# Second expert product of a routed expert layer: expert weights or activations as the stationary operand

## The chip, the cores and the metric

The kernel runs on one core of one Trainium2 chip. The metric is the device time of one execution in microseconds; lower is better. TensorE (PE) multiplies a stationary tile of up to 128x128, loaded beforehand, with a moving operand of up to 512 columns, and adds the result into PSUM banks of 512 fp32 columns per partition. ScalarE (ACT) and VectorE (DVE) read PSUM and write SBUF; SyncE (SP) issues most DMAs.

## The reference, cut to what matters

Two blocks run one after the other on 256 tokens of width 1024. The second block has two layers; each mixes (attention in layer 0, a short gated convolution in layer 1) and then adds a routed expert network:

```python
def peer_ffn(xn, w_query, sub_keys, expert_u, expert_v):
    ...                                   # top 16 of 16384 experts for each of 8 heads: ids idx, gates g
    def expert_block(args):
        xc, ic, gc = args
        u = jnp.take(expert_u, ic, axis=0)
        a = jnp.einsum('td,thkd->thk', xc, u).astype(jnp.float32)
        w = (gc * jax.nn.gelu(a, approximate=False)).astype(xc.dtype)
        v = jnp.take(expert_v, ic, axis=0)
        return jnp.einsum('thk,thkd->td', w, v)
    ...

x = x + peer_ffn(h, peer_w_query[i], peer_sub_keys[i], peer_u[i], peer_v[i])
```

## The kernel before, in words

The kernel doesn't gather experts. It multiplies all tokens with all 16384 experts in a dense first product (`expert_u`), multiplies the Gelu with a dense gate that is zero for experts not chosen, and multiplies the result `w` with all of `expert_v` (16384 x 1024). Each expert matrix comes as 64 chunks of 1 MB a layer, two chunks (j = 0, 1) to a pair, and passes a ring of four slots: SP loads `raw` (L477) when the slot's former chunk is used up (`w_used`), ACT writes its rounded high half `w_hi` (L1408), DVE writes the rest `w_lo` over `raw` (L1954). Every fp32 product is the sum of three: high x high, low x high, high x low.

A chunk of `expert_v` holds 2 x 128 experts (e = 0, 1), each row with 1024 features. The activations of these experts are split in the same way into `w_split` [128 experts, j, high or low, e, 256 tokens]: the high half by ACT (L1890 for the first 32 chunks of a layer, kept in SBUF in `gate_a`; L1898 for the other 32, fetched back from DRAM into `act_in` and weighed with `gate_in` by DVE at L2628), the low half by DVE (L2612). On DVE the order of one chunk n is: weigh the next, low half of chunk n, then `w_lo` of chunk n + 2.

In the second product the activations stand. For each e, each block of 128 tokens (tb) and each half of the features (dh), a 128x128 tile of `w_split` is loaded and 512 columns of weights move, three times (L1347 high x high, L1349 high activations x low weights, L1350 low activations x high weights). The four `mz` banks gather tokens x features over all 64 chunks of a layer. At the end the result has tokens on partitions, but the residual stream `xT` has features there. So ACT copies the banks of tb = 0 (L1903) and DVE those of tb = 1 (L2643) to `y_tok`, PE transposes 16 tiles of 128x128 into the `pp` banks (L1360), and DVE adds them to `xT` in four steps of two feature tiles (L2647), each of which signals `x_done`.

In layer 0 the convolution follows. Its opening product (`behind_experts` in `raw_pair`, n = 8) is laid out in four groups by the pairs of feature tiles: a group waits for `x_done` and for the split input `xs` (ACT L1470 writes the high half, DVE L1974 in `raw_low` the rest), and PE puts the column sums for the norm (L553) between the groups. Ahead of the adds, DVE has the last `w_lo` split (of the convolution's second chunk) and `shift_columns` in its queue. In layer 1 the kernel ends: SP sends out four pairs of feature tiles (L534) as they are done.

The first block's feed-forward product and others use `tile_product` (L577, L579): weights stand, the high and low halves of 256 tokens move as 512 columns past the high weights, and the high half as 256 columns past the low weights. The first expert product (`up`, L1280 to L1282) writes the four `pp` banks, read by Gelu (`gelu_done`); the gates' one-hot products (L1323) write the `mz` banks, read by DVE (`g_used`) and ACT (`g_copied`). Two adds of DVE to `xT`, the second waiting for the first, stand in `add_to_x` (L2052, L2054).

Of the kernel before, what the change touches and what calls it, by code (L numbers as in the profile page):

```python
# [192 lines left out]
def build(nc, x, cols, const, pick, lvmask, rel, bucket, c_row, ada, ffn_in, ffn_down, attn, out_w, hgrn, swa, conv,  # L193
# [10 lines left out]
    with ExitStack() as ctx:  # L204
# [69 lines left out]
        y_tok = at("y_tok", [P, TB, D], F32, A)  # L274
# [144 lines left out]
        y_mm, y_cp, y_cp1 = sem("y_mm"), sem("y_cp"), sem("y_cp1")  # L419
# [120 lines left out]
        def _(pe):  # L540
# [746 lines left out]
            def peer(l, n):  # L1287
# [42 lines left out]
                pe.wait_ge(g_used, g0 + HALF_CHUNKS)  # L1330
                pe.wait_ge(g_copied, g0 + HALF_CHUNKS)
                for g in range(P // EXP_J):
                    q = 2 * l + g
                    ph = plan[("expert_v", q)]
                    for rp, pair, half, lap in pairs_of(pe, ph):
                        for j in range(2):
                            pe.wait_ge(lo_ready, 2 * pair + j + 1)
                            pe.wait_ge(ws_lo, EXP_J // 2 * q + 2 * rp + j + 1)
                            first = g == 0 and isinstance(rp, int) and rp == 0 and j == 0
                            for e in range(2):  # L1340
                                for tb in range(TB):
                                    for dh in range(2):
                                        a = e * D + dh * 512
                                        acc = mz[:, 2 * tb + dh]
                                        tok = slice(tb * P, (tb + 1) * P)
                                        wh, wl = w_hi[:, 2 * half + j, a:a + 512], w_lo[:, 2 * half + j, a:a + 512]
                                        mm(acc, w_split[:, j, 0, e, tok], wh, start=(first and e == 0), stop=False,  # L1347
                                           skip_group_check=True)
                                        mm(acc, w_split[:, j, 0, e, tok], wl, start=False, stop=False, skip_group_check=True)  # L1349
                                        last = mm(acc, w_split[:, j, 1, e, tok], wh, start=False, stop=False,  # L1350
                                                  skip_group_check=True)
                            last.then_inc(w_used, 1)

                flat = pp.rearrange("p a b n -> p (a b n)")
                for k in range(KD):
                    if k % 4 == 0:
                        pe.wait_ge(y_cp, 2 * l + k // 4 + 1)
                        pe.wait_ge(y_cp1, 2 * l + k // 4 + 1)
                    for tb in range(TB):
                        last = nc.tensor.transpose(flat[:, k * T + tb * P:k * T + (tb + 1) * P],  # L1360
                                                   y_tok[:, tb, k * P:(k + 1) * P], ident)
                    if k % 2:
                        last.then_inc(y_mm, 1)
# [28 lines left out]
        def _(act):  # L1392
# [440 lines left out]
            def peer(l, n):  # L1833
# [48 lines left out]
                for g in range(P // EXP_J):  # L1882
                    q = 2 * l + g
                    ph = plan[("expert_v", q)]
                    if g == 0:
                        act.wait_ge(g_used, HALF_CHUNKS * (l + 1))
                        for rp, pair, half, lap in pairs_of(act, ph):
                            for j in range(2):
                                act.wait_ge(w_used, 2 * pair + j - 1)
                                f(w_split[:, j, 0], gate_a[:, bass.ds(4 * rp + 2 * j, 2), :], ACT.Copy).then_inc(ws_hi, 1)  # L1890
                                split_next(ph, rp, pair, half, lap, j)
                    else:
                        for rp, pair, half, lap in each_pair(ph):
                            for j in range(2):
# [3 lines left out]
                                f(w_split[:, j, 0], src, ACT.Copy).then_inc(ws_hi, 1)  # L1898
                                split_next(ph, rp, pair, half, lap, j)
                ph = plan[("expert_v", 2 * l + 1)]  # L1900
                act.wait_ge(w_used, 2 * (ph.pair0 + ph.pairs))
                for dh in range(2):
# [1070 lines left out]
```

## Time and profile before

| | |
|---|---|
| median of 3 runs | 3020.96 us (3019.37 to 3028.45) |
| span of the profiled execution | 3026.7 us |
| PE busy | 2927.1 us, 97% |
| DVE, ACT, POOL busy | 72%, 45%, 19% |
| second expert product, layer 0 (first to last matmul start) | 1747.76 to 2103.20 us |
| second expert product, layer 1 | 2667.37 to 3019.35 us |

The times of a row are in us from the start of the span unless marked ns. PE rows are matmuls, PEld rows weight loads, which overlap matmuls; a matmul's own duration reaches beyond the start of the next one, so steps between starts are what adds up. In a table of stretches, PEclk is the granted clock of PE, 1.00 being full speed (2.4 GHz) and 0.50 half of it (1.2 GHz). "Idle before" names how long the engine stood still before an instruction, and what released it.

### The profile page before, as it was taken

How to read it: one execution, taken by the hardware profiler on the slowest of the kernel's cores; microseconds unless marked ns; L12 is line 12 of the kernel's file. 1: busy time of each engine (PE TensorE's matmuls, PEld its weight loads, DVE VectorE, ACT ScalarE, POOL GpSimd, SP SyncE). 2: the span in 40 equal slices, each digit the busy share in tenths (PEclk: the TensorE clock that was granted, in tenths of full speed). 3: DMA queues.
4: the chain of work that ended last, by engine and by line, in shares of the span. 5: the costliest groups of instructions: out<-in, count | busy, mean ns of one | idle time of the engine just before them, and what ended most of it. 6: DMA issues, size and time to landing. Idle time of an engine off the chain costs nothing.

```text
span 3026.7 us, 49552 instructions
## 1 busy us (share of the span) xinstructions
PE 2927.1 (97%) x19456; PEld 2652.4 (88%) x19456; DVE 2173.4 (72%) x3232; ACT 1353.5 (45%) x1497; POOL 560.4 (19%) x311
## 2 busy tenths in 40 slices
PE   5998899999999999999999999999999999999999
PEld 4888788888899888799999988788999999988887
DVE  7788678888875755669867755566769967755565
ACT  4444454454534544544444444444344444444443
POOL 2310313123030210018810000000008830000000
PEclk9999999999999999999999999999999999999999
DMA  7776147877733655145566756676445556755685
GB/s 295 282 275 240 70 164 278 286 257 268 272 137 112 237 170 179 56 168 182 182 207 230 242 193 222 238 279 218 171 178 181 182 202 235 241 196 208 248 287 201
DMA packets 147054, 640.73 MB, mean 212 GB/s; under 512 B 12456, under 2 KB 46416, under 8 KB 90464
## 3 DMA queue, kind: packets, MB, share of 16 engines
q1 hardware_dynamic: 127104, 568.02, 53.3%
q10 hardware_dynamic: 19808, 70.79, 6.3%
q8 instruction: 92, 1.51, 0.2%
q14 instruction: 50, 0.41, 0.0%
HBM read 604.14 MB, written 34.62 MB: 211 GB/s over the span
## 4 chain that ended last, share of the span: by engine, by line
PE 63%; DVE 2%; DMA 2%; ACT 1%; issue 1%; DVEq 0%; ACTq 0%
PE pp L1280 8%; PE pp L1281 8%; PE pp L1282 8%; PE mz L1347 7%; PE mz L1349 7%; PE mz L1350 7%; PE pp L577 5%; PE pp L579 2%; PE pp L588 2%; PE pp L590 2%; PE pp L589 2%; PE mz L1323 2%; DMA raw<-expert_v 1%; DVE w_lo L1954 1%; ACT w_hi L1408 1%
## 5 line engine op out<-in xcount | busy, mean ns | idle before, releaser
L1954 DVE TENSOR_TENSOR w_lo<-raw,w_hi 128x2048 fp32r<-128x2048 f32 (+1 forms) x416 | 911.5, 2191 | 434.1 <-ACT w_hi L1408 433.3
L1408 ACT ACTIVATE w_hi<-raw 128x2048 fp32r<-128x2048 f32 (+1 forms) x486 | 893.8, 1840 | 566.5 <-DMA raw<-expert_v 366.3
L1280 PE MATMUL pp<-hs,w_hi 128*128 128x256 f32 x2048 | 585.8, 286 | 0.0
L1281 PE MATMUL pp<-hs,w_hi 128*128 128x256 f32 x2048 | 580.3, 283 | 0.0
L1282 PE MATMUL pp<-hs,w_lo 128*128 128x256 f32 x2048 | 580.2, 283 | 0.0
L577 PE MATMUL pp<-hs,w_hi 128*128 128x512 f32 x1408 | 512.0, 407 | 24.4 <-POOL hs L2840 12.9
L2783 POOL TENSOR_TENSOR w_lo<-raw,w_hi 128x2048 fp32r<-128x2048 f32 x64 | 319.6, 5007 | 1021.1 <-ACT w_hi L1408 1021.1
L1347 PE MATMUL mz<-w_hi,w_split 128*128 128x512 f32 x1024 | 402.7, 393 | 8.8 <-DVE w_split L2612 8.6
L1349 PE MATMUL mz<-w_lo,w_split 128*128 128x512 f32 x1024 | 400.8, 391 | 0.0
L1350 PE MATMUL mz<-w_hi,w_split 128*128 128x512 f32 x1024 | 400.6, 391 | 0.0
L579 PE MATMUL pp<-hs,w_lo 128*128 128x256 f32 x1408 | 399.8, 284 | 0.0
L1281 PEld LDWEIGHTS pp<-hs,w_hi 128*128 128x128 f32 x2048 | 393.5, 192 | 0.0
L1282 PEld LDWEIGHTS pp<-hs,w_lo 128*128 128x128 f32 x2048 | 393.1, 192 | 0.0
L1280 PEld LDWEIGHTS pp<-hs,w_hi 128*128 128x128 f32 x2048 | 393.0, 192 | 0.0
L577 PEld LDWEIGHTS pp<-hs,w_hi 128*128 128x128 f32 x1408 | 270.3, 192 | 98.7 <-DVE w_lo L1954 11.4
L577 PE MATMUL pp<-us,w_hi 128*128 128x512 f32 x960 | 345.9, 403 | 8.8 <-DVE both L1968 4.2
L579 PEld LDWEIGHTS pp<-hs,w_lo 128*128 128x128 f32 x1408 | 271.9, 193 | 0.0
L579 PE MATMUL pp<-us,w_lo 128*128 128x256 f32 x960 | 270.1, 281 | 0.0
L588 PE MATMUL pp<-xs,w_hi 128*128 128x256 f32 (+1 forms) x864 | 248.3, 287 | 6.2 <-issue 2.7
L590 PE MATMUL pp<-xs,w_lo 128*128 128x256 f32 (+1 forms) x864 | 244.7, 283 | 0.0
L589 PE MATMUL pp<-xs,w_hi 128*128 128x256 f32 x864 | 244.3, 283 | 0.0
L1347 PEld LDWEIGHTS mz<-w_hi,w_split 128*128 128x128 f32 x1024 | 193.3, 189 | 54.8 <-issue 7.4
(328 smaller groups left out, 4148.3 us busy)
## 6 DMA issues: line engine op xcount, KB each, us to landing
raw<-expert_u SPq DMA_DIRECT2D x128, 1024.0 KB, 4.8
raw<-expert_v SPq DMA_DIRECT2D x128, 1024.0 KB, 4.8
raw<-ffn_in SPq DMA_DIRECT2D x88, 1024.0 KB, 4.9
ada_raw<-ada ACTq DMA_DIRECT2D x116, 512.0 KB, 5.3
raw<-ffn_down SPq DMA_DIRECT2D x64, 704.0 KB, 5.0
raw<-out_w SPq DMA_DIRECT2D x16, 1024.0 KB, 4.8
raw<-hgrn SPq DMA_DIRECT2D x16, 1024.0 KB, 4.8
raw<-query SPq DMA_DIRECT2D x16, 1024.0 KB, 4.8
```

What stands on the lines that cost most here:

```text
L577: mm(outp, w_hi[:, slot, a:a + P], rhs[:, k0 + k].rearrange("p a t -> p (a t)"), start=(k0 + k == 0), stop=False, skip_group_check=True)
L579: last = mm(outp[:, 0:T], w_lo[:, slot, a:a + P], rhs[:, k0 + k, 0, :], start=False, stop=(k0 + k == last_k), skip_group_check=True)
L588: mm(outp[:, 0:T + more], wh, x_[:, 0:T + more], start=(k == 0), stop=False, skip_group_check=True)
L1280: mm(dst, wh, hs[:, k, 0, :], start=(k == 0), stop=False, skip_group_check=True)
L1281: mm(dst, wh, hs[:, k, 1, :], start=False, stop=False, skip_group_check=True)
L1282: last = mm(dst, wl, hs[:, k, 0, :], start=False, stop=(k == KD - 1), skip_group_check=True)
L1347: mm(acc, w_split[:, j, 0, e, tok], wh, start=(first and e == 0), stop=False, skip_group_check=True)
L1349: mm(acc, w_split[:, j, 0, e, tok], wl, start=False, stop=False, skip_group_check=True)
L1350: last = mm(acc, w_split[:, j, 1, e, tok], wh, start=False, stop=False, skip_group_check=True)
L1408: f(w_hi[:, slot, 0:n], raw[:, slot, 0:n], ACT.Copy).then_inc(hi_ready, 1)
L1954: v.tensor_tensor(w_lo[:, slot, 0:n], raw[:, slot, 0:n], w_hi[:, slot, 0:n].bitcast(F32), ALU.subtract)\
L2783: g_.tensor_tensor(w_lo[:, slot], raw[:, slot], w_hi[:, slot].bitcast(F32), ALU.subtract)\
```

## The change

Operands are exchanged: a 128x128 tile of expert weights stands (128 experts x 128 features, tile k of 8), and the split activations of all 256 tokens move: 512 columns (high and low halves side by side) past the high weights, 256 columns (high half) past the low weights. The result comes out with features on partitions, high and low parts in the two halves of a bank. Eight banks are needed, so `bank_of(k)` takes the four `pp` banks for k = 0, 1, 4, 5 and the four `mz` banks for the others. `w_split` is now [j, e, high or low, tokens], so that the two halves lie side by side. The copies to `y_tok` (ACT and DVE) and the transposes are gone.

The first chunk (`down_first`) goes over the `pp` banks first, with a wait for the last Gelu, and waits for the gate banks' readers ahead of k = 2. The last chunk (`down_last`) goes by k with e inside, and signals after each two tiles. DVE adds the two halves of a bank pair to `xT` one after the other, the second waiting for the first (`y_half`), so there are eight adds in place of four.

```diff
+        def bank_of(k):
+            return (pp[:, k // 4, k % 2] if k % 4 < 2 else mz[:, 2 * (k // 4) + k % 2])
...
-                for g in range(P // EXP_J):
-                    q = 2 * l + g
-                    ph = plan[("expert_v", q)]
+                def down_tile(half, j, e, k, start):
+                    a = e * D + k * P
+                    acc = bank_of(k)
+                    mm(acc[:, 0:2 * T], w_hi[:, 2 * half + j, a:a + P], w_split[:, j, e].rearrange("p a t -> p (a t)"),
+                       start=start, stop=False, skip_group_check=True)
+                    return mm(acc[:, 0:T], w_lo[:, 2 * half + j, a:a + P], w_split[:, j, e, 0], start=False, stop=False,
+                              skip_group_check=True)
...
+                def down(ph, q):
                     for rp, pair, half, lap in pairs_of(pe, ph):
                         for j in range(2):
-                            pe.wait_ge(lo_ready, 2 * pair + j + 1)
-                            pe.wait_ge(ws_lo, EXP_J // 2 * q + 2 * rp + j + 1)
+                            down_waits(q, rp, pair, j)
                             for e in range(2):
-                                for tb in range(TB):
-                                    for dh in range(2):
...
-                                        mm(acc, w_split[:, j, 0, e, tok], wh, start=(first and e == 0), stop=False,
-                                           skip_group_check=True)
-                                        mm(acc, w_split[:, j, 0, e, tok], wl, start=False, stop=False, skip_group_check=True)
-                                        last = mm(acc, w_split[:, j, 1, e, tok], wh, start=False, stop=False,
-                                                  skip_group_check=True)
+                                for k in range(KD):
+                                    last = down_tile(half, j, e, k, False)
                             last.then_inc(w_used, 1)
-                flat = pp.rearrange("p a b n -> p (a b n)")
-                for k in range(KD):
-                    if k % 4 == 0:
-                        pe.wait_ge(y_cp, 2 * l + k // 4 + 1)
-                        pe.wait_ge(y_cp1, 2 * l + k // 4 + 1)
-                    for tb in range(TB):
-                        last = nc.tensor.transpose(...)
+                def down_first(ph, q):
+                    pair, half = ph.pair0, ph.pair0 % 2
+                    down_waits(q, 0, pair, 0)
+                    for e in range(2):
+                        for k in (0, 1, 4, 5, 2, 3, 6, 7):
+                            if e == 0 and k == 0:
+                                pe.wait_ge(gelu_done, HALF_CHUNKS * (2 * l + 2))
+                            if e == 0 and k == 2:
+                                pe.wait_ge(g_used, g0 + HALF_CHUNKS)
+                                pe.wait_ge(g_copied, g0 + HALF_CHUNKS)
+                            last = down_tile(half, 0, e, k, e == 0)
...
+                def down_last(ph, q):
...
+                    down_waits(q, ph.rp0, pair, 1)
+                    for k in range(KD):
+                        for e in range(2):
+                            last = down_tile(half, 1, e, k, False)
+                        if k % 2 and k < KD - 1:
+                            last.then_inc(y_mm, 1)
+                    last.then_inc(w_used, 1)
...
-                                f(w_split[:, j, 0], gate_a[:, bass.ds(4 * rp + 2 * j, 2), :], ACT.Copy).then_inc(ws_hi, 1)
+                                f(w_split[:, j, :, 0], gate_a[:, bass.ds(4 * rp + 2 * j, 2), :], ACT.Copy).then_inc(ws_hi, 1)
...
-                for dh in range(2):
-                    f(y_tok[:, 0, dh * 512:(dh + 1) * 512], mz[:, dh], ACT.Copy).then_inc(y_cp, 1)
...
-                dve.wait_ge(w_used, 2 * (ph.pair0 + ph.pairs))
-                for dh in range(2):
-                    v.tensor_copy(y_tok[:, 1, dh * 512:(dh + 1) * 512], mz[:, 2 + dh]).then_inc(y_cp1, 1)
                 for b in range(4):
-                    dve.wait_ge(y_mm, 4 * l + b + 1)
-                    xb_ = xT[:, 2 * b:2 * b + 2].rearrange("p k t -> p (k t)")
-                    v.tensor_tensor(xb_, xb_, pp[:, b // 2, b % 2], ALU.add).then_inc(x_done, 2)
+                    if b < 3:
+                        dve.wait_ge(y_mm, 3 * l + b + 1)
+                    else:
+                        dve.wait_ge(w_used, 2 * (ph.pair0 + ph.pairs))
+                    ps = pp[:, b // 2] if b % 2 == 0 else mz[:, b - 1:b + 1]
+                    xb_ = xT[:, 2 * b:2 * b + 2]
+                    v.tensor_tensor(xb_, xb_, ps[:, :, 0:T], ALU.add).then_inc(y_half, 1)
+                    dve.wait_ge(y_half, 4 * l + b + 1)
+                    v.tensor_tensor(xb_, xb_, ps[:, :, T:2 * T], ALU.add).then_inc(x_done, 2)
                     if b and l == 0:
                         raw_low(NORMS - 2, 2 * b - 2)
                         raw_low(NORMS - 2, 2 * b - 1)
```

## Rows read from the trace of the kernel before

**Rows 1.** The page, busy us (share of the span) and instructions of each engine.
```profile
PE 2927.1 (97%) x19456; PEld 2652.4 (88%) x19456; DVE 2173.4 (72%) x3232; ACT 1353.5 (45%) x1497; POOL 560.4 (19%) x311
```

**Rows 2.** The page, costliest groups: count, busy us, mean ns, idle before.
```profile
L1347 PE MATMUL mz<-w_hi,w_split 128*128 128x512 f32 x1024 | 402.7, 393 | 8.8 <-DVE w_split L2612 8.6
```

**Rows 3.** Timeline of PE, undisturbed part of layer 0's second product: start us, us.
```profile
1779.95 0.39 PE L1347 MATMUL mz<-w_hi,w_split 128*128 128x512 f32 x1
...
1799.67 0.39 PE L1347 MATMUL mz<-w_hi,w_split 128*128 128x512 f32 x1
```

**Rows 4.** Timeline of PE, a feed-forward product of the first block.
```profile
700.14 0.39 PE L577 MATMUL pp<-hs,w_hi 128*128 128x512 f32 x1
700.37 0.28 PE L579 MATMUL pp<-hs,w_lo 128*128 128x256 f32 x1
...
707.42 0.39 PE L577 MATMUL pp<-hs,w_hi 128*128 128x512 f32 x1
```

**Rows 5.** Timeline of PE: first, fifteenth and last matmul start of each layer.
```profile
1747.76 0.77 PE L1347 MATMUL mz<-w_hi,w_split 128*128 128x512 f32 x1 [2.88 <-DVE w_split L2612]
...
1753.87 0.40 PE L1350 MATMUL mz<-w_hi,w_split 128*128 128x512 f32 x1
...
2103.20 0.39 PE L1350 MATMUL mz<-w_hi,w_split 128*128 128x512 f32 x1
...
2667.37 0.47 PE L1347 MATMUL mz<-w_hi,w_split 128*128 128x512 f32 x1 [2.88 <-DVE w_split L2612]
...
2672.25 0.39 PE L1350 MATMUL mz<-w_hi,w_split 128*128 128x512 f32 x1
...
3019.35 0.39 PE L1350 MATMUL mz<-w_hi,w_split 128*128 128x512 f32 x1
```

**Rows 6.** Waits in both stages: us in total, times, longest (layer 0, layer 1).
```profile
PEld mz L1347 <- DVE w_split L2612: 4.5, 7, 1.3
...
PEld mz L1347 <- DVE w_split L2612: 2.5, 6, 0.8
```

**Rows 7.** Timeline of SP and PE around one late start in layer 0.
```profile
1897.79 5.79 SPq L477 DMA_DIRECT2D raw<-expert_v  x2
...
1908.96 0.50 PE L1347 MATMUL mz<-w_hi,w_split 128*128 128x512 f32 x1 [0.33 <-DVE w_split L2612]
```

**Rows 8.** Timeline of DVE and PE from layer 0's second product to the convolution.
```profile
2101.36 2.29 DVE L1954 TENSOR_TENSOR w_lo<-raw,w_hi 128x2048 fp32r<-128x2048 f32 x1 [4.72 <-ACT w_hi L1408]
2104.40 1.29 DVE L2643 COPY y_tok<-mz 128x512 f32<-128x512 f32 x2
2107.82 0.88 DVE L1974 SCALAR_TENSOR_TENSOR xs<-xT,a_mul,xs 128x256 fp32r<-128x256 f32 x2 [0.56 <-ACT xs L1470]
...
2108.85 0.36 PE L588 MATMUL pp<-xs,w_hi 128*128 128x256 f32 x1 [1.67 <-DVE xs L1974]
...
2110.43 0.36 PE L588 MATMUL pp<-xs,w_hi 128*128 128x256 f32 x1
```

**Rows 9.** Timeline of all engines at the kernel's end.
```profile
3019.77 1.29 DVE L2643 COPY y_tok<-mz 128x512 f32<-128x512 f32 x2 [9.39 <-PE mz L1350]
...
3021.35 2.48 DVE L2647 TENSOR_TENSOR xT<-xT,pp 128x512 f32<-128x512 f32 x4 [0.28 <-PE pp L1360]
3022.06 2.13 SPq L534 DMA_DIRECT2D out<-xT  x4
```

**Rows 10.** Timeline of DVE: two adds to xT, the second waiting for the first.
```profile
399.78 0.48 DVE L2052 SCALAR_TENSOR_TENSOR xT<-pp,a_gate,xT 128x256 f32<-128x256 f32 x1
400.29 0.48 DVE L2054 SCALAR_TENSOR_TENSOR xT<-pp,a_gate,xT 128x256 f32<-128x256 f32 x1
400.69 0.48 DVE L2052 SCALAR_TENSOR_TENSOR xT<-pp,a_gate,xT 128x256 f32<-128x256 f32 x1
```

**Rows 11.** Stretches: length, busy us (count) of PE, PEld, DVE, ACT, POOL; PEclk, DMA, GB/s.
```profile
2105.20:2107.20 2.00, 1.94 (x16) 1.73 (x16) 1.72 (x3) 1.46 (x3) 0.00 (x0) 1.00 0.75 319
...
2668.90:2672.00 3.10, 3.10 (x9) 2.33 (x8) 2.26 (x2) 1.66 (x1) 0.00 (x0) 0.50 1.03 412
```

More of the change, by code:

```diff
@@ L1335, in peer, with down_waits @@
+                def down_waits(q, rp, pair, j):
+                    pe.wait_ge(lo_ready, 2 * pair + j + 1)
+                    pe.wait_ge(ws_lo, EXP_J // 2 * q + 2 * rp + j + 1)
+                def down(ph, q):
                     for rp, pair, half, lap in pairs_of(pe, ph):
                         for j in range(2):
-                            pe.wait_ge(lo_ready, 2 * pair + j + 1)
-                            pe.wait_ge(ws_lo, EXP_J // 2 * q + 2 * rp + j + 1)
-                            first = g == 0 and isinstance(rp, int) and rp == 0 and j == 0
+                            down_waits(q, rp, pair, j)
@@ new lines, in down @@
+                            last.then_inc(w_used, 1)
+                def down_first(ph, q):
[10 more added lines that the diff above has]
+                    last.then_inc(w_used, 1)
+                    down_waits(q, 0, pair, 1)
+                    for e in range(2):
+                        for k in range(KD):
+                            last = down_tile(half, 1, e, k, False)
+                    last.then_inc(w_used, 1)
@@ new lines, in down_last @@
+                def down_last(ph, q):
+                    pair, half = ph.pair0, ph.pair0 % 2
+                    down_waits(q, ph.rp0, pair, 0)
+                    for e in range(2):
+                        for k in range(KD):
+                            last = down_tile(half, 0, e, k, False)
+                    last.then_inc(w_used, 1)
+                    down_waits(q, ph.rp0, pair, 1)
+                    for k in range(KD):
+                        for e in range(2):
+                            last = down_tile(half, 1, e, k, False)
+                        if k % 2 and k < KD - 1:
+                            last.then_inc(y_mm, 1)
+                    last.then_inc(w_used, 1)
@@ L1365, in _ @@
+                ph = plan[("expert_v", 2 * l)]
+                down_first(ph.part(0, 1), 2 * l)
+                down(ph.part(1, ph.pairs - 1), 2 * l)
+                ph = plan[("expert_v", 2 * l + 1)]
+                down(ph.part(0, ph.pairs - 1), 2 * l + 1)
+                down_last(ph.part(ph.pairs - 1, 1), 2 * l + 1)
             pe.wait_ge(ones_in, 16)
@@ L1897, in peer @@
                                 src = act_in[:, rp % RING, j].rearrange("p e u t -> p e (u t)")
[L1898 removed]
+                                f(w_split[:, j, :, 0], src, ACT.Copy).then_inc(ws_hi, 1)
                                 split_next(ph, rp, pair, half, lap, j)
[L1900 to L1903 removed]
             act.wait_ge(c_in, 16 * 2)
```

15 lines of the change are left out of this document (2 added, 13 removed).

## The prediction

> **What bounds the kernel now.** I read the busy shares first: PE is busy for 97% of the span, every other engine for 72% or less [rows 1]. So a stage is as long as PE's stream in it, plus PE's waits. The change lies in the second expert product of each layer (lines L1347, L1349, L1350). The grouped view says that each line issues 1024 matmuls of 512 columns [rows 2], and the lines are alike, so there are 3072 in two layers, 24 for one chunk (one 1 MB load), 128 chunks in all. The mean duration of a matmul (393 ns) is of no use here, because matmuls overlap; the step from one start to the next counts. In the undisturbed timeline 87 steps take 1799.67 - 1779.95 = 19.72 us, so 226.7 ns for 512 columns [rows 3]. A chunk takes 24 x 0.2267 = 5.44 us.
>
> Then I read what the stage loses beside that. From the first start to the last there are 1535 steps in each layer, 347.9 us at 226.7 ns; they take 355.44 us in layer 0 and 351.98 us in layer 1 [rows 5]. So 7.5 and 4.05 us are lost. The first 14 steps (3.17 us at full rate) take 6.11 and 4.88 us, at least partly at the low clock; that is 2.94 and 1.71 us. What is left, 4.6 and 2.3 us, is late starts in the body, 6.9 us together. PE's weight loads waited there for the activations' split 7 and 6 times [rows 6]. The stages are therefore bound by PE's column stream, with a thin loss from late data.
>
> **The change part by part.**
>
> **The products.** In the new order 16 weight tiles of a chunk each take one matmul of 512 columns and one of 256. That is 12288 columns, as before (24 x 512), but 32 matmuls in place of 24. A feed-forward product of the first block already issues this pair, L577 and L579, on the same kinds of tiles: from 700.14 to 707.42 there are 21 pairs, 346.7 ns each, split as about 230 + 120 [rows 4]. A chunk becomes 16 x 0.3467 = 5.547 us, 0.107 us more. The difference is a fixed share: 226.7 less half of it is 113 ns, the short matmul takes 120, so halving the columns doesn't halve the step. For 128 chunks: **+13.65 us**, all on PE's path. From below the price is nothing (if columns alone counted), from above I see no row over 346.7 for a full-rate pair.
>
> **Late starts.** A slower chunk gives loads more time. On VectorE the activations' low half of chunk n+1 is queued behind the weights' low half of chunk n+2, whose load is issued when chunk n-2 is used up. So the chain has two chunks, 10.88 us now. In one case it took from the issue at 1897.79 to PE's start at 1908.96, 11.17 us [rows 7]. Two longer chunks give 0.21 us more; with 13 waits [rows 6] that is **-2.8 us**. The bounds are 0 (loads slow down with the consumer) and -6.9 (no late start is left).
>
> **Opening of the stage.** The first matmul waits as before for the split; it was VectorE's w_split that ended the 2.88 us of idle [rows 5]. The added waits (last Gelu, gates copied) guard the pp and mz banks. They end before w_split does, because the split itself needs all gates used; PE's later instructions queue behind them at no cost. If this cover went, the copy of the gates would be the next release. The split's new layout changes strides only: 0. Both layers' low-clock openings stay.
>
> **The end of layer 1.** Now, from the last matmul's end (3019.35 + 0.39 = 3019.74) VectorE and ScalarE copy, PE transposes, and the fourth add ends at 3021.35 + 2.48 = 3023.83: 4.09 us [rows 5, 9]. All of it goes but the adds. In the new order the last chunk's second half of work is ordered by output tile, so two tiles are ready every 4 x 0.3467 = 1.39 us, the first three pairs before PE's end. Each pair needs two adds of 512 elements, the second waiting for the first. The existing twin, L2052 and L2054, has starts 0.51 us apart at 0.48 us duration, so the wait costs 0.03, and the next add follows 0.40 after [rows 10]. One add of 512 elements lasts 0.69 us at a step of 0.60 (two copies of that size 1.29, four adds 2.48 [rows 9]). That makes 0.69 + 0.03 + 0.61 = 1.33 us for a pair, just under 1.39, so VectorE keeps up. After PE's end there is 0.03 + 0.69 + 0.03 + 0.69 = 1.44 us. That saves 2.65. The output DMAs, four issued in 2.13 us now [rows 9], are spread; the last runs alone, which I estimate at 0.15. Together **-2.8 us**; bounds -2.0 (if VectorE falls behind by half a pair) and -3.2.
>
> **The end of layer 0.** Here VectorE isn't free when PE ends (2103.20 + 0.39 = 2103.59, call it E). It splits the next weights until 2101.36 + 2.29 = 2103.65, then shifts columns, and starts the copies at 2104.40 [rows 8], E + 0.8. That split hangs on a load issued two chunks before E, so it comes 0.2 us earlier against E: VectorE is free at E + 0.55. From there, pairs of adds (1.33) and low halves of the next input (0.44 each, two in 0.88 [rows 8]) alternate: three pairs of adds and four low halves, 5.75 us, end near E + 6.3. PE's second group of the convolution waits for that; now it starts at 2110.43, E + 6.84 [rows 8]. So **-0.45 us**. The adds have doubled, which eats most of what the copies and transposes give back; bounds -1.5 and +1.3 (the fourth pair of adds ends later than now; other PE work covers it unless the norm's sum is late).
>
> **The clock.** Between E and the convolution's start at 2108.85 PE now does nothing but the transposes, 1.94 us of 5.26; the granted clock is 1.00 during them, and matmuls of 256 columns last 0.36 us behind them as at full rate [rows 8, 11]. In the new order there is one idle stretch of about 4.2 us. After the idle 2.88 us at layer 1's opening the clock went to 0.50 (1.2 GHz) for 3.1 us [rows 11], 1.5 us after work came back. I take such a fall to be likelier than not. PE waits anyway until E + 6.3, so about half of that opening's 1.71 us or a little more is paid: **+1.2 us**, bounds 0 (as in the gap now) and +2.94 (layer 0's opening [rows 5]). The Trainium skill ("TensorE: Matmul & The Clock Gate", Part 4: PE-mode transpose) says that a transpose doesn't count as a busy PE in the same way. By that the gap before was idle in this sense too and still kept its clock, so the new one would, and the sum would be 1.2 us less, +7.6.
>
> **Sum.** 13.65 - 2.8 - 2.8 - 0.45 + 1.2 = +8.8 us. Against the profiled execution this is 3026.7 + 8.8 = 3035.5 us of span. That execution is 5.7 us longer than the median, so its late starts are at the high side; the change of 8.8 is applied to the median: 3020.96 + 8.8 = **3030 us**.
>
> **The rivals.**
> Late data doesn't yield: loads arrive as late as now, and the low clock costs the full 2.94. Then 13.65 - 2.8 - 0.45 + 2.94 = +13.3, 3034 us. For it: loads and fetches share the DMA queues. Against: the chain's budget is set by PE's own pace.
> Late data goes altogether and the clock holds: 13.65 - 6.9 - 2.8 - 0.45 = +3.5, 3024.5 us. For it: only 13 waits in 128 chunks, some 0.5 us each [rows 6].
> Columns alone set the time, so that equal columns cost the same: 0 - 2.8 - 2.8 - 0.45 = -6, 3015 us, not slower; together with no late start left and no drop at either opening it would even be measurably faster. It decides from a pair at 340 ns (1.5 x 226.7) on. Against it stand 21 pairs at 346.7 [rows 4]. The Trainium skill (same page, Part 2: Back-to-back issue gap) gives a fixed share of about 2.5 ns a matmul when warm. An estimate from it: 1024 more matmuls, 2.6 us, a sum of -2.3 and 3018.7 us. The trace disagrees with its step: 226.7 ns for 512 columns leaves some 13 ns.
> The pair doesn't reach its rate, because the accumulator bank now changes with every tile while L577 stays in one: 10 ns for each of 2048 pairs would be 20 us, 3050. Against: the old stream changes bank every third matmul, and its mean over 87 steps is 226.7 ns [rows 3].
>
> **How the numbers follow.** A measurement of this kernel tells about 0.3% (9.06 us) from no change. Forecast 0.62, with its own range 3026 to 3034, nearly half of it above the bound; late data as now 0.16; no late data 0.14; equal columns 0.05; slow pair 0.03. Slower by over 0.3%: 0.30 + 0.16 + 0.03, 0.49. Faster by over 0.3%: 0.03, from equal columns with openings undisturbed. Within: 0.32 + 0.14 + 0.02, 0.48. The range leaves out equal columns, the slow pair and the outer parts of the two middle rivals: 3023 to 3037. The likeliest time is at the bound itself; the sign, longer, is far surer than the size.
>
> **What would show it.** Pairs in the expert stage starting every 347 ns and chunks of 5.55 us; fewer waits for w_split; adds of the first three pairs before PE's end in layer 1, the last add 1.4 us after it; one idle stretch of about 4 us ahead of the convolution and a granted clock of 0.50 behind it. A pair near 340 ns, or stage lengths (first to last start) under 354 us, would make the forecast wrong downwards; steps over 350 ns upwards.

## The result and the profile after

The changed kernel takes 3039.61 us (median of 14 runs, 3024.66 to 3045.94), the kernel before 3023.92 us in the same measurement (14 runs, 3014.74 to 3034.96). The ratio is 1.0045 with an interval of 1.003 to 1.006, about +13.6 us (the two medians differ by 15.7): slower, and by more than the +8.8 us forecast. The time lies 2.6 us above the upper end of the range. The kernel before is itself 2.96 us above the 3020.96 of the three runs that the forecast rested on.

The profiled executions are 3037.1 us of span after and 3026.7 before, +10.4 us. Of that, -3.49 us arose ahead of the second expert products, where nothing was changed. -0.26 us lies between the parts that follow, nearly all of it because a stage's last matmul now lasts 0.28 us in place of 0.39. The parts that the change touches add up to +14.15 us: +8.16 in layer 0's stage, +6.83 in layer 1's, +2.15 from layer 0's stage into the convolution, -2.99 at the kernel's end.

The page after, busy shares and two of the four groups of the new lines (L1338 is the 512-column product, L1340 the 256-column one), answering to [rows 1, 2]:

```profile
PE 2941.2 (97%) x20448; PEld 2699.2 (89%) x20448; DVE 2174.8 (72%) x3236; ACT 1351.1 (44%) x1493; POOL 560.2 (18%) x311
...
L1338 PE MATMUL pp<-w_split,w_hi 128*128 128x512 f32 x1024 | 382.2, 397 | 8.4 <-DVE w_split L2643 8.4
...
L1340 PE MATMUL mz<-w_split,w_lo 128*128 128x256 f32 x1024 | 287.0, 280 | 0.0
```

PE stays the bound at 97%. It has 992 matmuls more (1024 in the products, less the 32 transposes).

The timeline of PE: first and last start of the stage in each layer, answering to [rows 5]:

```profile
1744.27 0.47 PE L1338 MATMUL pp<-w_split,w_hi 128*128 128x512 f32 x1 [2.83 <-DVE w_split L2643]
...
2107.87 0.28 PE L1340 MATMUL mz<-w_split,w_lo 128*128 128x256 f32 x1
...
2674.04 0.47 PE L1338 MATMUL pp<-w_split,w_hi 128*128 128x512 f32 x1 [2.83 <-DVE w_split L2643]
...
3032.85 0.28 PE L1340 MATMUL mz<-w_split,w_lo 128*128 128x256 f32 x1
```

The stages are 363.60 and 358.81 us long, where 1023 pairs of 346.7 ns and a last step of 0.23 us make 354.87. Layer 0 is 8.7 us over that, layer 1 only 3.9. Two undisturbed stretches of the same two lines show most of the difference. First, the table of stretches of 40 us, one in each layer (columns as in [rows 11]); then starts from the timeline, a little inside them:

```profile
1760.00:1800.00 40.00, 40.00 (x228) 34.70 (x227) 20.25 (x14) 17.04 (x14) 0.00 (x0) 1.00 0.56 185
2730.00:2770.00 40.00, 40.00 (x232) 35.29 (x231) 20.58 (x15) 17.28 (x15) 0.00 (x0) 1.00 0.54 184
```
```profile
1759.89 0.40 PE L1338 MATMUL pp<-w_split,w_hi 128*128 128x512 f32 x1
...
1799.81 0.40 PE L1338 MATMUL pp<-w_split,w_hi 128*128 128x512 f32 x1
...
2730.48 0.39 PE L1338 MATMUL mz<-w_split,w_hi 128*128 128x512 f32 x1
...
2769.65 0.39 PE L1338 MATMUL mz<-w_split,w_hi 128*128 128x512 f32 x1
```

Both stretches have the granted clock at 1.00, no idle time, and nearly the same DMA share. Yet the first has 228 matmuls in 40 us and the second 232. From 1759.89 to 1799.81 there are 113 pairs, 353.3 ns each; from 2730.48 to 2769.65 also 113, 346.6 ns each. **The same alternation of 512 and 256 columns runs at two rates**, and the forecast knew one. In what follows "fast rate" is 346.7 ns a pair and "second rate" 353.3 ns; a chunk of 16 pairs is 5.547 or 5.65 us. The steps in nanoseconds show where the second rate loses: it repeats after three pairs, two of some 350 ns (237 + 112, 233 + 117) and one of 361 (241 + 120); at the fast rate all pairs are alike (230 + 117). In this execution some 950 of layer 0's 1024 pairs are at the second rate and some 80 of layer 1's; that is about 6.4 and 0.6 us, 7.0 in all. The weight loads don't tell the rates apart: at both, each starts 1 to 6 ns after the start of a matmul.

It could have been seen before. This is another long stretch of the feed-forward lines of [rows 4], in the trace of the kernel before:

```profile
470.11 0.40 PE L577 MATMUL pp<-hs,w_hi 128*128 128x512 f32 x1
...
548.43 0.28 PE L579 MATMUL pp<-hs,w_lo 128*128 128x256 f32 x1
```

The start at 548.43 is that of the last short matmul; 221.5 pairs lie between, 353.6 ns each. The 21 pairs of [rows 4] stood in a stretch at the fast rate. That trace has four uninterrupted stretches of some 270 such pairs: two at the second rate (from 75 and from 453 us), two at the fast one (from 650 and from 1009 us).

**The end of layer 0.** VectorE, then PE, then the table of stretches (answering to [rows 8, 11]):

```profile
2107.08 0.69 DVE L2679 TENSOR_TENSOR xT<-xT,pp 128x512 f32<-128x512 f32 x1
2107.87 0.69 DVE L2681 TENSOR_TENSOR xT<-xT,pp 128x512 f32<-128x512 f32 x1
2108.47 0.68 DVE L2679 TENSOR_TENSOR xT<-xT,mz 128x512 f32<-128x512 f32 x1
...
2109.87 0.88 DVE L2005 SCALAR_TENSOR_TENSOR xs<-xT,a_mul,xs 128x256 fp32r<-128x256 f32 x2
```
```profile
2110.89 0.36 PE L591 MATMUL pp<-xs,w_hi 128*128 128x256 f32 x1 [2.74 <-DVE xs L2005]
...
2111.68 1.62 PE L556 MATMUL mz<-consts,sq 128*128 128x1 f32 x8
2113.16 0.56 PE L591 MATMUL pp<-xs,w_hi 128*128 128x256 f32 x1
2113.52 0.41 PE L592 MATMUL pp<-xs,w_hi 128*128 128x256 f32 x1
...
2133.01 0.36 PE L591 MATMUL pp<-xs,w_hi 128*128 128x256 f32 x1 [1.77 <-DVE pj L2024]
```
```profile
2111.80:2122.00 10.20, 10.20 (x50) 10.20 (x49) 6.38 (x10) 4.66 (x7) 0.00 (x0) 0.50 0.06 25
```

PE's last matmul ends at 2107.87 + 0.28 = 2108.15 (E). The adds begin at E - 1.07, because the last `w_lo` split ran earlier than I assumed, and PE idles 2.74 us, not some 4. So the convolution starts at E + 2.74 in place of E + 5.26, and its second group at E + 5.01 in place of E + 6.84. Then the granted clock is 0.50 for 10.2 us. The convolution reaches its next outside wait (for `pj`) after 22.12 us; before, the same work took 17.45 us, from 2108.85 [rows 8] to this line:

```profile
2126.30 0.36 PE L588 MATMUL pp<-xs,w_hi 128*128 128x256 f32 x1 [1.77 <-DVE pj L1993]
```

So 2.52 us are won, 4.67 lost.

**The end of the kernel**, VectorE and SP (answering to [rows 9]):

```profile
3028.93 0.69 DVE L2679 TENSOR_TENSOR xT<-xT,pp 128x512 f32<-128x512 f32 x1 [5.57 <-PE pp L1340]
3029.72 0.69 DVE L2681 TENSOR_TENSOR xT<-xT,pp 128x512 f32<-128x512 f32 x1
3030.36 0.69 DVE L2679 TENSOR_TENSOR xT<-xT,mz 128x512 f32<-128x512 f32 x1
...
3033.17 0.69 DVE L2679 TENSOR_TENSOR xT<-xT,mz 128x512 f32<-128x512 f32 x1
3033.96 0.69 DVE L2681 TENSOR_TENSOR xT<-xT,mz 128x512 f32<-128x512 f32 x1
...
3030.44 4.57 SPq L537 DMA_DIRECT2D out<-xT  x4
```

Three of four pairs of adds start before PE ends at 3033.13. The last add ends at 3034.65, PE's end + 1.52, and the span 2.45 us later (2.87 before). From PE's end to the span's end it is 3.97 us in place of 6.96.

### The profile page after: what moved, and what is told of

Read it like the earlier page. It is cut to its first block, busy times and chain, and to the rows that moved or that the text cites. A ratio compares the mean times of both kernels' runs of the same rounds, so it can differ in the third digit from the quotient of the medians.

```text
span 3037.1 us, 51508 instructions
## 1 busy us (share of the span) xinstructions
PE 2941.2 (97%) x20448; PEld 2699.2 (89%) x20448; DVE 2174.8 (72%) x3236; ACT 1351.1 (44%) x1493; POOL 560.2 (18%) x311
## 4 chain that ended last, share of the span: by engine, by line
PE 66%; DVE 2%; DMA 1%; ACT 1%; issue 1%; ACTq 0%; DVEq 0%
PE pp L1283 8%; PE pp L1284 8%; PE pp L1285 8%; PE pp L1338 7%; PE mz L1338 7%; PE pp L580 5%; PE pp L1340 4%; PE mz L1340 4%; PE pp L582 2%; PE pp L591 2%; PE pp L593 2%; PE pp L592 2%; PE mz L1326 2%; DMA raw<-expert_v 1%; PE mz L556 1%
## 5 line engine op out<-in xcount | busy, mean ns | idle before, releaser
L1338 PE MATMUL pp<-w_split,w_hi 128*128 128x512 f32 x1024 | 382.2, 397 | 8.4 <-DVE w_split L2643 8.4
L1338 PE MATMUL mz<-w_split,w_hi 128*128 128x512 f32 x1024 | 382.5, 397 | 0.0
L1340 PE MATMUL mz<-w_split,w_lo 128*128 128x256 f32 x1024 | 287.0, 280 | 0.0
L1340 PE MATMUL pp<-w_split,w_lo 128*128 128x256 f32 x1024 | 286.8, 280 | 0.0
```

The costliest lines, as they stand in the source:

```text
L1338: mm(acc[:, 0:2 * T], w_hi[:, 2 * half + j, a:a + P], w_split[:, j, e].rearrange("p a t -> p (a t)"), start=start, stop=False, skip_group_ ...
L1340: return mm(acc[:, 0:T], w_lo[:, 2 * half + j, a:a + P], w_split[:, j, e, 0], start=False, stop=False, skip_group_check=True)
```

## The experiments

The theory behind the first runs: the alternation has two steady rates, and waits or interruptions choose between them (A). The rival: the rate belongs to a place in the program or to what runs beside it there (B).

**e1_again**: the changed kernel once more, unaltered.

> The changed kernel, unaltered, for a second trace. In the first one the 512 + 256 pair of the expert stage kept 353.3 ns in layer 0 and 346.7 ns in layer 1, both at a granted clock of 1.00, and it went from one to the other only at a wait. Theory A (two steady rates of an alternating stream, drawn anew at every interruption): the same code shows another distribution over the two rates, stage lengths from first to last start between 356 and 366 us per layer, not the same split as before. Rival B (the rate belongs to the place in the program, for example to layer 0's buffers or its neighbours' traffic): layer 0 again 353.3 ns throughout, about 363.6 us, layer 1 again 346.7 ns, about 358.8 us.

3039.2 us. The table of stretches, at 20 us each in layer 0:

```profile
1760.00:1780.00 20.00, 20.00 (x115) 17.37 (x114) 10.23 (x8) 7.88 (x7) 0.00 (x0) 1.00 0.53 190
1800.00:1820.00 20.00, 20.00 (x117) 17.47 (x116) 9.95 (x8) 8.27 (x7) 0.00 (x0) 1.00 0.54 191
```

The second rate ends at a late start at 1791.48, and 5.55 us a chunk hold from there to the next one, at 1925.43; the stretch from 1800 is at the fast rate here and at the second in the other execution. Layer 1, nearly all fast there, has the second rate here in some 900 of its 1024 pairs. The stages are 362.62 and 362.35 us; the second rate costs 10.3 us. B falls: the same instructions at the same place have either rate. The part of A that the trace shows is where the rate changes. In the four profiles with this order in the stage's body (the change, this run, e7 and e8) it changes 14 times, each time at the head of a chunk that started late, once (the first profile, 2865.10) by only some 20 ns; some ten other late starts left it as it was.

**e2_grouped8 and e5_group2**: no strict alternation. For each group of tiles, first all 512-column products, then all 256-column ones (eight tiles, or two).

```diff
-                    mm(acc[:, 0:2 * T], w_hi[...], w_split[:, j, e]...)
-                    return mm(acc[:, 0:T], w_lo[...], w_split[:, j, e, 0], ...)
+                    for e, k in tiles:                     # 8 tiles, or 2
+                        mm(bank_of(k)[:, 0:2 * T], w_hi[...], w_split[:, j, e]...)
+                    for e, k in tiles:
+                        last = mm(bank_of(k)[:, 0:T], w_lo[...], w_split[:, j, e, 0], ...)
```

> The changed kernel with the order of matmuls altered: for each chunk and e first the eight of 512 columns, then the eight of 256, in place of alternating pairs (groups of four in the last chunk half). Same matmuls, same columns. Theory A: without alternation there is one rate, 226.7 and 120 ns, 346.7 ns for a tile everywhere, in both layers; stages of about 357 to 359 us each, the kernel some 5 to 10 us shorter than the changed one, ratio to the kernel before about 1.002, and less spread between runs. Rival B (place or traffic): layer 0 keeps some 353 ns a tile, ratio 1.0045. Rival C (changing the bank with every matmul is what costs): the bank changes with every matmul here, so it would be slower than the changed kernel.

> The changed kernel with groups of two: 512, 512, 256, 256 columns, and so on; so the width changes half as often as in pairs and four times as often as in groups of eight. Groups of eight took 349.2 ns a tile in every stretch, 20 ns over the plain sum for each round of long and short. If a round of width changes costs 20 ns wherever it stands, two tiles cost 20 more and a tile takes 356.7 ns, a chunk 5.71 us, 128 chunks 34 us over the kernel before less some 5, ratio about 1.009. If, as in the pairs, the alternation settles into one of two rates, a tile takes 346.7 in some stretches and some 353 in others, ratio 1.002 to 1.005. If it settles into the lower one always: 346.7, ratio about 1.001.

Eight tiles: 3034.99 us, ratio 1.0043 (1.0026 to 1.006). Two tiles: 3034.88 us, ratio 1.0048 (1.0034 to 1.0062). The timeline of PE with eight tiles, two starts of a group 15 groups apart, and then with two tiles, 64 groups apart:

```profile
1801.27 0.63 PE L1340 MATMUL pp<-w_split,w_hi 128*128 128x512 f32 x2
...
1843.17 0.63 PE L1340 MATMUL pp<-w_split,w_hi 128*128 128x512 f32 x2
```
```profile
1799.63 0.63 PE L1340 MATMUL pp<-w_split,w_hi 128*128 128x512 f32 x2
...
1844.21 0.63 PE L1340 MATMUL pp<-w_split,w_hi 128*128 128x512 f32 x2
```

Both orders have one rate in both layers: 41.90 / 120 = 349.2 ns a tile in groups of eight, 44.58 / 128 = 348.3 in groups of two. Grouping takes the two rates away, but ends between them. So the forecast for groups of eight (346.7 ns, a gain of 5 to 10 us) failed, and none of the three tile times forecast for groups of two came. Against the changed kernel's 1.0045 neither is a measurable gain. Groups of eight change the bank with every matmul and still take less than the second rate, so bank changes aren't its price.

**e3_three256**: the high product in two halves, so every matmul has 256 columns, 48 a chunk.

```diff
-                    mm(acc[:, 0:2 * T], w_hi[...], w_split[:, j, e]..., start=start, ...)
+                    mm(acc[:, 0:T], wh, w_split[:, j, e, 0], start=start, ...)
+                    mm(acc[:, T:2 * T], wh, w_split[:, j, e, 1], start=False, ...)
```

> The changed kernel with the 512-column matmul split into two of 256 columns, so that a tile takes three matmuls of 256: 48 a chunk in place of 32, the same 12288 columns, one width only. If each matmul has a fixed share of 13.3 ns beside its columns, a tile takes 3 x 120 = 360 ns without a second rate, a chunk 5.76 us, 0.32 us over the kernel before: 128 chunks make 41 us, less some 5 us of late starts and ends, ratio about 1.012. If columns alone set the time and the second rate was all of the difference, a chunk stays at 5.44 us and the ratio is about 0.999. If loads of weights set it (one load per matmul of 192 ns busy, hidden now), 48 loads would take over 9 us a chunk.

3052.44 us, ratio 1.0098 (1.0069 to 1.0128). Two starts 366 steps apart:

```profile
1800.01 0.28 PE L1339 MATMUL pp<-w_split,w_hi 128*128 128x256 f32 x1
...
1843.93 0.28 PE L1339 MATMUL mz<-w_split,w_hi 128*128 128x256 f32 x1
```

Every step is 120.0 ns, 360 ns a tile. With 226.7 ns for a uniform stream of 512 columns this gives, if the share is the same at both widths, 106.7 ns for 256 columns and a share of 13.3 ns for each matmul. The columns are the same in all these kernels; a matmul more in each tile costs 13.3 ns more (340.0 as 1.5 matmuls of 512 columns, 346.7 as two, 360.0 as three). The forecast's step of a fixed share is confirmed; uniform streams show no second rate. The share belongs to the full clock. In layer 0's opening of the kernel before, where the granted clock was 0.50, twelve steps of 512 columns lead from the line below to 1753.87 [rows 5]:

```profile
1748.75 0.63 PE L1350 MATMUL mz<-w_hi,w_split 128*128 128x512 f32 x1
```

That is 426.7 ns each: twice the columns at half the clock, four times the 106.7 ns, with no share left over.

**e4_before_grouped**: the kernel before, with the feed-forward products (L577, L579) in groups of their tiles.

```diff
                 for k in range(kn):
                     mm(outp, w_hi[...], rhs[:, k0 + k]..., ...)
+                for k in range(kn):
                     last = mm(outp[:, 0:T], w_lo[...], rhs[:, k0 + k, 0, :], ...)
```

> The kernel before, with the same regrouping in the first block's products (tile_product): for a tile row first all matmuls of 512 columns, then all of 256. The second expert product stays as it was, with activations standing. Theory A: these pairs show both rates in the trace of before too (353.6 ns from 470 to 548 us, 346.7 from 645 to 807), 2368 pairs with a mean near 349.5; grouped they all take 346.7, so 5 to 8 us are gained, ratio 0.9975 to 0.9985, and the runs spread less than 3014.7 to 3035.0 us. Rival B (the slow rate comes from other engines' traffic in those stretches): no gain, ratio 1.000. Rival D (grouping keeps the low half of the weights or the next input waiting): a loss of a few us in the openings that wait tile by tile.

3022.69 us, ratio 1.0000 (0.9985 to 1.0016): a miss. Four groups of eight tiles in the timeline:

```profile
720.16 2.00 PE L577 MATMUL pp<-hs,w_hi 128*128 128x512 f32 x8
...
731.33 2.00 PE L577 MATMUL pp<-hs,w_hi 128*128 128x512 f32 x8
```

11.17 / 32 = 349.1 ns a tile. In the kernel before, the 2131 steps from pair to pair at full clock and without a wait average 349.5. Grouping only replaces the mix of both rates by one rate near its mean.

**e6_reset, e9_reset_two, e10_swap_first**: is it chance which rate follows an interruption, or the way in which the alternation is entered? In e6 the first tile of each chunk takes three matmuls of 256 columns, in e9 the first two tiles; in e10 the first tile's two matmuls change places.

```diff
+                    if e == 0 and k == 0:                  # e9: k < 2
+                        mm(acc[:, 0:T], wh, w_split[:, j, e, 0], start=start, ...)
+                        mm(acc[:, T:2 * T], wh, w_split[:, j, e, 1], start=False, ...)
+                    else:
                         mm(acc[:, 0:2 * T], wh, w_split[:, j, e]..., start=start, ...)
```
```diff
+                    if e == 0 and k == 0 and not start:    # e10
+                        mm(acc[:, 0:T], w_lo[...], w_split[:, j, e, 0], ...)
+                        return mm(acc[:, 0:2 * T], w_hi[...], w_split[:, j, e]..., ...)
```

> The changed kernel with the first tile of every chunk split into three matmuls of 256 columns, so that each chunk's alternation starts anew behind an even stream; 13.3 ns more a chunk, 1.7 us in all. If the rate is chosen by how the stream is entered (theory A), every chunk now enters it alike: all chunks take one and the same time, either 5.56 us (346.7 ns a pair, ratio about 1.002) or 5.66 us (353.3 ns, ratio about 1.006), and interruptions no longer change it for longer than a chunk. If the rate is set from outside (place, traffic), stretches of both kinds remain, as in the two traces of the changed kernel.

> The first two tiles of every chunk (e = 0, k = 0 and 1) take three matmuls of 256 columns each, 34 matmuls a chunk; the same products are computed. With one such tile every undisturbed chunk stood in the second rate (5.66 us = 0.360 + 15 x 0.3533). Theory A, a chunk's rate follows from how its alternation is entered: all chunks alike again, either 2 x 0.360 + 14 x 0.3467 = 5.574 us (the entry with two short tiles takes the first rate; ratio about 1.0045) or 2 x 0.360 + 14 x 0.3533 = 5.666 us (ratio about 1.007). Rival B, the rate is drawn by chance at each interruption and the uniform result with one tile was luck: both lengths appear, in runs of several chunks.

> In the first tile of every chunk but each layer's first the two matmuls change places: 256, 512, then 512, 256 and so on; the number of matmuls and columns stays. Theory A, the rate follows from how the alternation is entered: all chunks alike, near 5.55 us (ratio about 1.003) or near 5.65 us (about 1.006). Rival B, chance at each interruption: both lengths in runs of several chunks, ratio about 1.0045 as in the change itself.

e6: 3044.95 us, ratio 1.0071 (1.0052 to 1.0091). e9: 3043.14 us, 1.0071 (1.005 to 1.0092). e10: 3047.17 us, 1.0091 (1.0069 to 1.0113). Starts at the head of a chunk in each, seven chunks apart (e6; e9, first tile; e10):

```profile
1799.35 0.28 PE L1340 MATMUL pp<-w_split,w_hi 128*128 128x256 f32 x1
...
1838.97 0.28 PE L1340 MATMUL pp<-w_split,w_hi 128*128 128x256 f32 x1
```
```profile
1805.42 0.28 PE L1340 MATMUL pp<-w_split,w_hi 128*128 128x256 f32 x1
...
1845.08 0.28 PE L1340 MATMUL pp<-w_split,w_hi 128*128 128x256 f32 x1
```
```profile
1803.43 0.28 PE L1339 MATMUL pp<-w_split,w_lo 128*128 128x256 f32 x1
...
1843.01 0.28 PE L1339 MATMUL pp<-w_split,w_lo 128*128 128x256 f32 x1
```

5.66, 5.666 and 5.654 us a chunk, in both layers, in nearly all chunks; the exceptions lie at the opening, at a late start or within a few chunks of one. Each of these irregularities is followed by the second rate. So it isn't drawn anew at every disturbance by even chances: behind these three entries it is the second in nearly every chunk. That the entry decides the rate at a late start, too, is argued from this and not shown. An entry that leads to the fast rate in every chunk I did not find, and what in PE holds the rate isn't shown by any run. The three ratios are what the new product costs with nearly every chunk at the second rate.

**e7_plain_last**: the last chunk's second half in the plain order (e outside k), so no tile is finished early; this leaves the adds behind PE's end.

```diff
-                    for k in range(KD):
-                        for e in range(2):
...
+                        for e in range(2):
+                            for k in range(KD):
...
-                        if k % 2 and k < KD - 1:
-                            last.then_inc(y_mm, 1)
+                                if j and e and k == KD - 2:
+                                    last.then_inc(y_mm, 3)
```

> The changed kernel with the last chunk half in the order of the others (all tiles of e = 0, then of e = 1), so that the tiles come ready only at PE's end; the signals for the first three pairs come one tile before the end. Prices the new order of the last chunk alone. In layer 1 four pairs of adds at 1.39 us lie behind PE's end: the last add ends 5.6 us after it in place of 1.52, the kernel's end moves out by 4.1 us, which is later than with copies and transposes (4.09 before). In layer 0 the first add starts at PE's end in place of 1.07 us ahead of it: the convolution starts about 1.1 us later. If the adds were not what sets the end, nothing would move.

3040.34 us. The first and the last add in layer 1:

```profile
3030.43 0.69 DVE L2675 TENSOR_TENSOR xT<-xT,pp 128x512 f32<-128x512 f32 x1 [9.46 <-PE mz L1340]
...
3035.39 0.69 DVE L2677 TENSOR_TENSOR xT<-xT,mz 128x512 f32<-128x512 f32 x1
```

PE ends at 3030.74 here, the last add 5.34 us later, the span 7.8 us later; with the order of the change 1.52 and 3.97. So the order by output tile is worth 3.8 us, and without it the end of the kernel would be 0.8 us longer than before.

**e8_warm**: six products of constants (12 matmuls in the trace) ahead of the convolution's first group.

```diff
                     for b in range(4):
                         pe.wait_ge(x_done, x0 + 2 * b + 2)
+                        if b == 0:
+                            keep_warm(pp[:, 0, 0], 6)
```

> The changed kernel with six matmuls of constants (256 columns, fp32) on PE ahead of the convolution's first product, in the bank that it overwrites, behind the first pair of adds. In the kernel's two traces the granted clock was 0.50 for 10.2 and 6.8 us from about there. If it is the idle stretch of 2.7 us that lets the clock fall, it stays at 1.00 here, the convolution's opening (first matmul to the one behind the wait for pj) takes 17.5 us as in the kernel before in place of 22.1, and the layer's handover is 2 to 4 us shorter, ratio about 1.003 to 1.004. If the column sums and short groups of the opening itself let it fall, the clock is 0.50 there all the same and nothing is gained. If the warming delays the product by more than it saves, the handover is longer by up to 2 us.

3033.35 us, ratio 1.0039 (1.0022 to 1.0056). PE's timeline and the stretch from the constants to the wait for `pj`:

```profile
2113.53 2.83 PE L549 MATMUL pp<-consts 128*128 128x256 f32 x12 [2.29 <-DVE xT L2683]
2116.01 0.47 PE L591 MATMUL pp<-xs,w_hi 128*128 128x256 f32 x1
...
2116.92 0.95 PE L556 MATMUL mz<-consts,sq 128*128 128x1 f32 x8
```
```profile
2113.60:2133.60 20.00, 18.23 (x144) 17.74 (x145) 12.39 (x20) 11.18 (x17) 0.00 (x0) 1.00 0.31 102
```

The clock stays at 1.00, the column sums take 0.95 us in place of 1.62, and the convolution's opening takes 17.59 us (2116.01 to 2133.60), as before the change (17.45). Although the convolution starts 2 us later, the handover from PE's end takes 22.35 us, 2.5 less than in the changed kernel's first profile and 0.6 less than in e1_again. In the ratio the gain doesn't show; both stages were almost wholly at the second rate in this profile.

That the 4.67 us are the clock's doesn't rest on e8 alone. In all twelve profiles the length of the convolution's opening, from its first matmul to the wait for `pj`, follows the time that the granted clock spends at 0.50 in it: 17.5 to 17.6 us with none (both kernels with the old products, e3, e8), 19.1 us with 3.4 (e7), 20.55 with 6.8 (e1, e9), 22.1 with 10.2 (the change, e2, e5, e6, e10). The opening of e3, behind 2.15 us without work and without constants:

```profile
2117.46 0.36 PE L591 MATMUL pp<-xs,w_hi 128*128 128x256 f32 x1 [2.15 <-DVE xs L2006]
...
2135.09 0.36 PE L591 MATMUL pp<-xs,w_hi 128*128 128x256 f32 x1 [1.77 <-DVE pj L2025]
```

So the clock fell in eight of the nine profiles of the new order without the constants, and held in the one with them. That the constants keep it is likely, but one profile doesn't show it.

No version of the changed kernel was measured as fast as the kernel before.

## Why the prediction was right or wrong

The direction held, the size did not. In us, term by term, against the two profiles of the changed kernel (each against the one profile of before; the rows are rounded, the sums are the profiles' own):

| term | predicted | first profile | e1_again |
|---|---|---|---|
| products at the fast rate | +13.65 | +13.9 | +13.9 |
| second rate | 0 | +7.0 | +10.3 |
| late starts | -2.8 | -2.9 | -3.8 |
| openings of the stage | 0 | -3.0 | -2.9 |
| end of layer 0, with the clock | +0.75 | +2.15 | +0.26 |
| end of layer 1 | -2.8 | -3.0 | -3.0 |
| sum | +8.8 | +14.15 | +14.8 |

**The step that failed is the price of a pair.** The forecast took 346.7 ns from 21 pairs and wrote that from above it saw "no row over 346.7 for a full-rate pair". The same two lines have 353.6 ns a pair for 78 us in the same trace. The term was mis-sized by 7.0 and 10.3 us in the two profiles (9.7 and 12.9 in e7 and e8, which have the same order in the stage's body); 2048 x 6.67 ns = 13.65 us are possible. The forecast's own sign of being wrong upwards, steps over 350 ns, is what came; its rival of a slow pair had a chance of 0.03. A bound from both rates would have been +13.65 to +27.3. With the mean of the kernel before, 349.5 ns, it would have been 2048 x (349.5 - 340.0) = +19.5, a sum of +14.6. That this is close to what was measured is partly luck: the second rate cost more than this mean's 5.8 us, and the openings gave back 3 us that no forecast had. The rival that feared a pair above its rate named bank changes. The changed kernel at its fast rate changes the bank with every tile and takes the 346.7 ns of [rows 4]; e3 changes it every third matmul and keeps 120.0 ns; and the feed-forward of the kernel before, which keeps one bank for several tiles, has both rates. So the rival's fear was right and its reason was not.

**Fixed share: right.** Chunks at the fast rate are 5.547 us, to the nanosecond the forecast's. Equal columns don't cost the same; e3 puts the share at 13.3 ns. (The rival of equal columns left the clock's 1.2 us out of its -6, while its variant at -2.3 had it in; neither came near.) By the 2.5 ns of the Trainium skill ("TensorE: Matmul & The Clock Gate", Part 2: Back-to-back issue gap) e3 would have cost an estimated 2048 x 2.5 = 5 us more than the changed kernel. Its tile shows 360.0 against 346.7 ns, 27 us at the fast rate, so the traces don't agree with the Trainium skill here.

**Late starts: right in sum.** PE's late starts in the bodies fell from 13, 6.9 us, to five, 4.0 us; the three longest (1.6, 0.5 and 1.05 us) still wait for `w_split`. In e1_again 3.1 us are left.

**Openings of the stage: missed, to the good.** I left them as they were. Before, layer 0's opening lost 2.94 us; in the new order an opening loses either 1.4 to 1.7 us, with the low clock, or under 0.1, without it. The longer loss of layer 0 is in both profiles with the old products (2.92 in e4_before_grouped), and in none of the ten with the new. What removed it was not tried apart, and two profiles against ten don't show that the order did.

**End of layer 0: two errors that partly cancel.** The handover came earlier than forecast (second group at E + 5.01, forecast E + 6.3, before E + 6.84), since VectorE was free before E. The clock cost 4.67 us, above the bound of 2.94: I took the price from a stage opening that got its clock back after 3.1 us [rows 11], while here 10.2 us pass at 0.50, and half of that is 5.1. The length varies from none (e3) to 10.2 us (five of the nine profiles without e8's constants), so the length in one execution was no bound. The gap of 2.74 us ahead of it has no work at all on PE; the one before, longer, held transposes, and the clock held, in both profiles with the old products. By the sentence on transposes of the Trainium skill (same page, Part 4: PE-mode transpose) both gaps should have been alike to the clock. They were not in eight of the nine profiles whose gap is empty.

**End of layer 1: right.** -2.99 for -2.8. An add waiting for its twin leaves a gap of 0.10 us, not 0.03, so the last add ends at 1.52 us, not 1.44; the output's tail became 0.4 us shorter where I had added 0.15. e7 shows that the gain hangs on the order by output tile.

**The numbers.** +8.8 went on a median of three runs, and the kernel before came out 3 us higher with 14. Against 3023.92 the forecast would be 3032.7, inside its own range but still below what was measured. The range's upper end allowed +16 us over 3020.96; the same +16 over 3023.92 is 3039.9, which would just have held the 3039.61. So the base had its part in the miss, but the price of the pair is what moved the centre. With a pair priced from both rates the range would have reached to about 3043.

## What to carry to other kernels

Before one stretch prices a step, measure the same line in several stretches at full clock, and take the mean over all of them as the price and each extreme as a bound. Splitting the same columns over more matmuls costs a share for each of them. A gap that loses its last small work on PE can cost more behind it than it gives back ahead.

## What the runs showed of the hardware

- A stream of matmuls that alternates 512 and 256 columns has two steady rates at the same granted clock, 346.7 and 353.3 ns a pair, the latter with every third pair 11 ns longer than its neighbours; it keeps one for up to 180 us and was seen to change only at a late start or where the pattern was broken. Uniform streams of 512 (226.7 ns) or 256 columns (120.0 ns) have one. At a granted clock of 0.50 the 512 columns take 426.7 ns, without the 13.3 ns that each matmul adds at 1.00.
- In groups of eight the pair costs 349.2 ns, 20 ns over the fast rate for each round of eight; in groups of two 348.3.
- After 2.74 us without work PE's clock was at 0.50 for 10.2 us, though PE was busy throughout; behind gaps of 2.2 to 3.6 us in eight other profiles it was there for 0 to 10.2 us. In the one profile with six constant products in the gap it stayed at 1.00.
